# Head-stacked products in the chunked RWKV-7 scan of an encoder trunk

**Profile.** One profiled execution on the slowest core, in us unless ns is written; L12 is line 12 of the kernel. 1 busy time (PEld: TensorE's weight loads), 2 busy tenths in 40 slices (PEclk: granted clock), 3 DMA queues, 4 the chain that ended last, 5 costly groups with the idle time before them and its releaser, 6 DMA issues.

```text
span 1668.3 us, 36359 instructions; the slowest of 8 cores (1650.9 to 1668.3 us)
## 1 busy us (share of the span) xinstructions
PE 1515.5 (91%) x13392; PEld 974.3 (58%) x13392; DVE 752.3 (45%) x1401; ACT 606.0 (36%) x1281; POOL 430.9 (26%) x700
## 2 busy tenths in 40 slices
PE   7999998799998899999999999999998879888966
PEld 4443343576443356666666667665467546677956
DVE  2099942503122554565556565432172334434822
ACT  3154426423252333434343354332124212224752
POOL 2167620340001353334443334320120111100200
PEclk9999887799999999999999998999999989898977
DMA  6222210221421212121112121111434412234432
GB/s 178 80 81 69 64 51 25 79 74 63 151 64 45 75 53 57 35 50 47 46 31 54 44 53 20 33 50 39 172 110 139 124 55 77 77 116 154 153 98 90
DMA packets 102627, 128.26 MB, mean 77 GB/s; under 512 B 73307, under 2 KB 77019, under 8 KB 101406
## 3 DMA queue, kind: packets, MB, share of 16 engines
q1 hardware_dynamic: 102454, 125.93, 25.3%
HBM read 116.31 MB, written 9.60 MB: 75 GB/s over the span
## 4 chain that ended last, share of the span: by engine, by line
PE 75%; issue 9%; DVE 8%; ACT 7%; DMA 1%; POOL 0%; DVEq 0%; ACTq 0%; SPq 0%; POOLq 0%
PE ps L547 30%; PE ps L870 14%; PE ps L622 4%; PE ps L606 3%; PE ps L650 3%; PE ps L571 3%; PE ps L892 3%; PE ps L712 2%; PE ps L668 2%; PE ps L746 1%; PE ps L701 1%; PE ps L594 1%; PE ps L849 1%; PE ps L639 1%; DVE ps L1657 1%
## 5 line engine op out<-in xcount | busy, mean ns | idle before, releaser
L547 PE MATMUL ps<-xn,ring 128*128 128x512 f32 x1168 | 567.8, 629 | 6.8 <-ACT z_in L1072 6.0
L547 PEld LDWEIGHTS ps<-xn,ring 128*128 128x128 f32 x1168 | 219.4, 198 | 256.6 <-issue 253.5
L1657 DVE SCALAR_TENSOR_TENSOR ps<-z_pad,apar,ps 128x512 f32<-128x512 f32 (+1 forms) x240 | 121.8, 594 | 0.2 <-issue 0.2
L547 PE MATMUL ps<-loc_n,ring 128*128 128x134 f32 x768 | 108.4, 299 | 3.1 <-DVE loc_n L1566 1.8
L547 PEld LDWEIGHTS ps<-loc_n,ring 128*128 128x128 f32 x768 | 101.4, 207 | 9.5 <-issue 8.9
L1446 POOL TENSOR_TENSOR z_pool<-z_pool,z_tap 128x512 f32<-128x512 f32 (+1 forms) x80 | 89.9, 1124 | 18.2 <-POOL z_pool L1446 14.8
L1456 POOL TENSOR_TENSOR na_bm<-na_bias,na_mask 67x2048 f32<-67x2048 f32 x8 | 37.1, 4633 | 214.6 <-DVE scores L1580 113.2
L1425 POOL TENSOR_SCALAR memn<-memr,gain 128x256 f32<-128x256 f32 x32 | 32.3, 1028 | 206.6 <-PE ps L668 109.3
L701 PE MATMUL ps<-square,exps 67*128 67x67 f32 (+1 forms) x224 | 28.2, 270 | 55.0 <-DVE exps L1595 27.7
L1183 ACT ACTIVATE z_tap<-z_pad,apar 128x512 f32<-128x512 f32 (+1 forms) x112 | 66.5, 628 | 31.4 <-POOL z_pool L1446 25.7
L622 PE MATMUL ps<-br,ring 128*128 128x512 f32 (+1 forms) x256 | 76.6, 444 | 0.0
(11 more groups left out here) (210 smaller groups left out, 2740.2 us busy)
## 6 DMA issues: line engine op xcount, KB each, us to landing
ring<-in_w_a SPq DMA_DIRECT2D x56, 512.0 KB, 3.9
ring<-in_w_b SPq DMA_DIRECT2D x37, 512.0 KB, 3.3
ring<-in_w_c SPq DMA_DIRECT2D x36, 512.0 KB, 3.6
ring<-in_w_out SPq DMA_DIRECT2D x16, 640.0 KB, 4.5
ring<-in_w_out SPq DMA_DIRECT2D x20, 512.0 KB, 3.6
ring<-in_w_mem SPq DMA_DIRECT2D x16, 512.0 KB, 3.8
spill_l<-ab SPq DMA_DIRECT2D x32, 128.0 KB, 2.5
inv_t<-spill_x SPq DMA_DIRECT2D x32, 128.0 KB, 2.9
```

What stands on the lines that cost most here:

```text
L547: ins = mm(ps[:, n % 2, 0:w], ring[:, n % RING, k * P:(k + 1) * P], src[:, k, 0:w], start=k == 0, stop=k == KD - 1)
L1657: v_.go(conv_taps[c % 2], stt(new, at(c), tap(c), old, ALU.mult, ALU.add))
```

**Timings so far.**

- time, median of 3 runs: 1658.05 us
- the profiled execution's own time, and its span: 1669.83 us, 1668.3 us (core 4)
- spans of the 8 cores: 1650.9 to 1668.3 us
- granted TensorE clock, mean of each core: 0.939 to 0.955
- busy, TensorE / weight loads / VectorE / ScalarE / GpSimd: 1515.5 / 974.3 / 752.3 / 606.0 / 430.9 us
- chain of work that ended last: TensorE 75%, VectorE 8%, ScalarE 7%
- scan products, line 870, on that chain: 14%

**Computes.**

```python
def wkv_scan(r, w, kk, b, v, k, reverse):
    """S_t = S_{t-1}(diag(w_t) - kk_t^T b_t) + v_t^T k_t ; y_t = S_t r_t. Inputs (B,T,H,N)."""
    def step(S, inp):
        r_t, w_t, kk_t, b_t, v_t, k_t = inp
        sa = jnp.einsum('bhvk,bhk->bhv', S, kk_t)
        S = S * w_t[:, :, None, :] - sa[..., None] * b_t[:, :, None, :] + v_t[..., None] * k_t[:, :, None, :]
        return S, jnp.einsum('bhvk,bhk->bhv', S, r_t)
    S0 = jnp.zeros((bsz, nh, n, n), jnp.float32)
    _, ys = lax.scan(step, S0, xs, reverse=reverse)
...
for d in range(2):
    kk = k * kg
    kk = kk * lax.rsqrt(jnp.maximum(jnp.sum(kk * kk, -1, keepdims=True), 1e-24))
    k_eff = k * (1.0 + (a - 1.0) * ka)
    wkv.append(wkv_scan(r, decay, kk, kk * a, v, k_eff, d == 1))
```

**Change tried.** The strict and inclusive pairs of a chunk are formed by one product with 128 stationary columns (both factors side by side), per head, into bank 4 + head; the buffer pk holds the key-side rows of a head on one half of the partitions and its value-side rows on the other. Transposed factors (bk_t) and values with the solved residual (vu) are stacked in the same way, so that outputs and states take one 128-row product where they took two 64-row products. Turns go head by head, some across the halves. The part of the residual that needs no state is formed for the whole work ahead of the chain, and VectorE adds the state's part. The levels' mask is multiplied in after the product, by VectorE, and no longer by GpSimd ahead of it. ScalarE copies by halves of the partitions. The slot tables change with the steps.

```diff
-PE_AT = (("ass", "a", "ag", "app", "a", "gppp", "as", "app", "ap", "app", "ap", "ap"),
...
+PE_AT = (("ass", "ap", "agp", "pp", "ap", "gaap", "aas", "pp", "ap", "ap", "ap", "ap"),
...
+        pk = sb("pk", 3, 2, 2, QUAD, P, stack=wkv)
+        bk_t, vu = (sb(n, 2, 2, 2, QUAD, C, stack=wkv) for n in ("bk_t", "vu"))
+        inv_t = sb("inv_t", 2, 2, QUAD, C, stack=wkv)
+        inv, prod_4, prod_5 = (sb(n, 2, QUAD, C, stack=wkv) for n in ("inv", "prod_4", "prod_5"))
+        rhs = sb("rhs", 2, 2, QUAD, C, stack=wkv)
...
+        def turned(n, what):
+
+            return 7 * n + {"av": 2, "ke": 4, "xv": 6, "w": 7}[what]
+
+        def residuals(g, m):
+
+            return 8 * g + 2 * m - 2 * (g // QUADS + 1)
...
-                    def pairs(g, n, d):
-
+                    def rows_(h):
+                        return slice(64 * h, 64 * h + 64)
+
+                    def pairs(g, d, h):
+
+                        q, r, out = g // QUADS, rows_(h), ps[:, 4 + h, :]
+                        pe.wait_ge(prepared, (part_no(q, d) + 1) * FINAL)
+                        if d:
+                            pe.wait_ge(q_masked, 4 * g + h + 1)
+                        elif g:
+                            pe.wait_ge(q_turned, turned(g - 1, "w" if h else "xv"))
                         for c in range(QUAD):
                             first = 256 * (g % QUADS) + c * C
-                            ins = heads(ps[:, 4, c * P:(c + 1) * P].rearrange("p (x t) -> p x t", x=2),
-                                        tokens((av, ke)[n], 2, g, d, c), ar[:, (g // QUADS) % 3, d, :, first:first + C],
-                                        start=True, stop=True)
+                            ins = mm(out[:, c * P:(c + 1) * P].rearrange("p (x t) -> p x t", x=2),
+                                     avke[r, q % 2, d, QUAD * (g % QUADS) + c, :, :], ar[r, q % 3, d, :, first:first + C], start=True, stop=True)
                         ins.then_inc(q_pairs, 1)
 
-                    def turn(at, g, d, rows):
+                    def factors(g, d, x):
+
+                        return lambda c: avke[:, (g // QUADS) % 2, d, QUAD * (g % QUADS) + c, x, :]
+
+                    def turn(bank_, at, h, to, rows):
 
                         for c in range(QUAD):
-                            for h in range(2):
-                                r = slice(64 * h, 64 * h + 64)
-                                ins = mm(ps[r, 4, at + c * C:at + (c + 1) * C], tokens(rows, 2, g, d, c)[r], ident[r, r],
-                                         start=True, stop=True)
+                            ins = mm(ps[rows_(to), bank_, at + c * C:at + (c + 1) * C], rows(c)[rows_(h)],
+                                     ident[rows_(h), rows_(h)], start=True, stop=True)
                         return ins
...
+                                pe.wait_ge(q_masked, 4 * n + 3)
                                 for d in range(2):
-                                    pe.wait_ge(*((q_turned, 3 * n + 1) if d else (q_masked, 4 * n + 2)))
-                                    turn(0, n, d, av)
-                                    turn(QUAD * C, n, d, ke).then_inc(q_turn, 1)
-                                    yield
+                                    for h in range(2):
+                                        ins = turn(4, d * QUAD * C, h, h, factors(n, d, h))
+                                ins.then_inc(q_turn, 1)
+                                yield
+                                pe.wait_ge(q_masked, 4 * n + 4)
+                                if n:
+                                    pe.wait_ge(i_x, 4 * n)
                                 for d in range(2):
-                                    pe.wait_ge(*((q_masked, 4 * n + 3) if d else (q_turned, 3 * n + 2)))
-                                    pairs(n, 1, d)
-                                    yield
-                                pe.wait_ge(q_masked, 4 * n + 4)
+                                    for h in range(2):
+                                        ins = turn(5, d * QUAD * C, h, 1 - h, factors(n, d, 1 - h))
+                                ins.then_inc(q_turn, 1)
+                                yield
+                                pe.wait_ge(q_turned, turned(n, "av"))
                                 for d in range(2):
-                                    ins = turn(d * QUAD * C, n, d, xv)
+                                    for h in range(2):
+                                        ins = turn(4, d * QUAD * C, h, 1 - h, lambda c: tokens(xv, 2, n, d, c))
+                                ins.then_inc(q_turn, 1)
+                                yield
+                                pe.wait_ge(q_turned, turned(n, "xv"))
+                                for d in range(2):
+                                    for c in range(QUAD):
+                                        at = (d * QUAD + c) * C
+                                        for h in range(2):
+                                            other = rows_(1 - h)
+                                            ins = mm(ps[rows_(h), 5, at:at + C], pk[other, n % 3, h, d, c, 0:C],
+                                                     vu[other, n % 2, h, d, c, :], start=True, stop=True)
                                 ins.then_inc(q_turn, 1)
                                 yield
                             for d in range(2):
-                                if n + 1 < WORKS:
-                                    lt_pairs(n + 1, d)
-                                yield
+                                for h in range(2):
+                                    if n + 1 < WORKS:
+                                        pairs(n + 1, d, h)
+                                    yield
...
-                            heads(out, vt[:, now, d, m, :], ak[:, now, d, m, C:P], start=first_chunk(g, m), stop=False)
-                            heads(out, unew[:, d, m, :], ab[:, g % 3, d, m, C:P], start=False, stop=True).then_inc(c_y, 1)
+                            for h in range(2):
+                                ins = mm(out[rows_(h)], vu[:, now, h, d, m, :], pk[:, g % 3, h, d, m, C:P],
+                                         start=first_chunk(g, m), stop=True)
+                            ins.then_inc(c_y, 1)
 
                         def bank(d, n):
                             return ps[:, 2 + d, n * C:(n + 1) * C]
 
                         for m in range(QUAD):
-                            for d in range(2):
-                                if first_chunk(g, m):
-                                    pe.wait_ge(q_turned, 3 * g + 3)
-                                    if g:
-                                        pe.wait_ge(c_yt, 2 * g)
-                                else:
+                            if not first_chunk(g, m):
+                                for d in range(2):
                                     pe.wait_ge(c_st, states_before(g, m) - 1 + d)
                                     if m == 0:
-                                        pe.wait_ge(q_turned, 3 * g + 3)
                                         pe.wait_ge(c_yt, 2 * g)
-                                    heads(bank(d, 0), tokens(dx, 3, g, d, m), state[:, d, m % 2, :], start=True, stop=False)
-                                heads(bank(d, 0), ak[:, now, d, m, 0:C], vt[:, now, d, m, :], start=first_chunk(g, m), stop=True)\
-                                    .then_inc(c_r, 1)
+                                    heads(bank(d, 0), tokens(dx, 3, g, d, m), state[:, d, m % 2, :], start=True, stop=True).then_inc(c_r, 1)
                             gap(3 * m)
                             if m == 0:
                                 pe.wait_ge(i_x, 4 * g + 4)
                             for d in range(2):
-                                pe.wait_ge(c_rt, 8 * g + 2 * m + d + 1)
+                                if first_chunk(g, m):
+                                    pe.wait_ge(q_turned, turned(g, "w"))
+                                    if g:
+                                        pe.wait_ge(c_yt, 2 * g)
+                                else:
+                                    pe.wait_ge(c_rt, residuals(g, m) + d + 1)
                                 if m:
                                     outputs(d, m - 1)
-                                heads(bank(d, 1), inv_t[:, now, d, m, :], rhs[:, d, m, :], start=True, stop=True).then_inc(c_u, 1)
+                                heads(bank(d, 1), inv_t[:, now, d, m, :], rhs[:, now, d, m, :], start=True, stop=True).then_inc(c_u, 1)
                             gap(3 * m + 1)
                             for d in range(2):
-                                pe.wait_ge(c_ut, 8 * g + 2 * m + d + 1)
+                                pe.wait_ge(c_ut, 2 * (8 * g + 2 * m + d + 1))
                                 if m == QUAD - 1:
                                     outputs(d, m)
                                 if not last_chunk(g, m):
```

(125 more changed lines are left out.)

65 lines of the change are left out of this document (26 added, 39 removed).

**Effect.** New time over old: 1.0412, so slower.

The kernel became slower: 1728.03 us (median of 4 runs), ratio to the kernel before 1.0412, 95% interval [1.0336, 1.0488]. The profiled execution took 1723.6 us; the spans of its cores are 1704.1 to 1722.1 us, their granted clock 0.931 to 0.947. The medians lie 70 us apart and the two profiled executions 54 us; what follows accounts for the 54.

The account below looks back on a forecast made before the run. TensorE was taken to bound the kernel; its streamed terms summed to plus 1.1 us per work, plus 18 us over the scan, of which a few might return: 1669 us expected, 8 in 10 between 1628 and 1708.

Parts of the forecast that it names:

- latencies on the other engines matter little: Scan: TensorE is busy 97.28 of 100 us, VectorE 54.84 and ScalarE 41.67, so TensorE's streaming sets the time.
- the clock stays at full speed: Scan: TensorE's busy share from 700 to 800 us was read at full clock; the sum has no clock term.
- A dozen changes of array shape per work: Outputs go 64 rows, 128 rows, 64 rows: a dozen new changes at about 0.05 us, plus 0.6 us per work.
- Turns (transposes by a product with the identity) plus 2.2 us per work: Four turns in a row in one quadrant: 96 instructions per work at 0.055 us instead of 0.032, plus 2.2 us.
- Pairs of factors unchanged: Pairs fall from 32 products to 16 per work, each alone on its half of rows; streamed time stays 3.4 us.
- Chain couples (a product for either head) minus 2.7 us: Chain falls from 60 couples to 37 per work, if two 64-column halves on 128 rows overlap: minus 2.7 us.
- state-free residual plus 1.0: The residual part needing no state adds 8 couples per work, plus 1.0 us.
- The strongest way to the other side: TensorE paced by instructions at 0.03 us: 93 fewer save 2.8 us per work, ending at 1613 us; over 2% faster: 0.16.

**Why the prediction was wrong.**

The prediction summed what TensorE streams (plus 18 us over the scan), took 11 us net, and held that waits for other engines matter little: 1669 us, and between 1628 and 1708. The direction was right, but the kernel took 1728.03 us, 4.1% more than before [3.4%, 4.9%]. About 56 us of it lie in the scan's stage on one core (core 2, 617.4 to 673.5 us), and that alone is outside the range.

**The main cause has two parts.** The smaller is TensorE's own work: weighted by the granted clock, it grew by 24 us (593 to 617). The larger, 32 us, is time that TensorE lost around waits for VectorE: 15 us of idle time (24.5 to 39.8 us) and 17 us of lower clock behind it (1.00 to 0.97 on average).

**That latencies on the other engines matter little, as TensorE was busy 97 of 100 us and VectorE 55: wrong, and the step that failed.** The share of busy time said nothing of how late VectorE may be. With the kernel before and 41 us more of VectorE work in the scan (its masks done twice), the stage took 25.3 us more with the same TensorE program: 16.4 idle, 8.9 busy, most of it (7) at a lower clock. The change adds 54 us of VectorE there. Waits of TensorE in the stage (us in total, times, longest): before, all that VectorE ended and those for the residual's copy on ScalarE:

```profile
PE ps L870 <- DVE inv L1839: 5.2, 8, 0.7
PE ps L870 <- DVE ak L1809: 1.4, 3, 0.5
PE ps L870 <- ACT rhs L1324: 1.3, 3, 0.9
PE ps L870 <- DVE ab L1809: 1.0, 2, 0.8
```

After, the four longest that VectorE ended:

```profile
PE ps L897 <- DVE pk L1830: 10.3, 9, 3.1
PE ps L876 <- DVE rhs L1890: 8.1, 9, 4.2
PE ps L922 <- DVE inv L1870: 5.3, 6, 1.4
PE ps L993 <- DVE rhs L1890: 3.5, 3, 1.5
```

All waits ended by VectorE come to 7.6 us before and 32.3 after; those ended by ScalarE fell from 16.4 to 6.6. The masks of the pairs (pk; ak and ab before) cost 10.3 us where they cost 2.4, and the residual add (rhs), which the change moves from a ScalarE copy to VectorE, 11.6 where the copy cost 1.3. With the masks done twice in the kernel before, the waits ended by VectorE rose to 24.5 us.

The residual add is on the chain from state to state, and it stands behind the preparation's steps in VectorE's program order. The timeline of the kernel after, core 2, shows it (idle time before an entry and its releaser in brackets):

```profile
1044.13 1.21 ACT L1337 ACTIVATE vu<-ps 64x512 f32<-64x512 f32 x2 [1.70 <-PE ps L908]
1045.36 1.28 ACT L1312 ACT_TABLE_LOAD   x1
1046.65 0.63 ACT L1312 ACTIVATE sg<-sg 128x512 f32<-128x512 f32 x1
1047.38 0.63 ACT L1313 ACTIVATE sg<-sg 128x512 f32<-128x512 f32 x1
1048.11 0.75 DVE L1787 SCALAR_TENSOR_TENSOR xk<-xk,bpar,sg 128x512 f32<-128x512 f32 x1 [4.47 <-ACT sg L1313]
1049.03 0.36 DVE L1890 TENSOR_TENSOR rhs<-ps,rhs 128x64 f32<-128x64 f32 x2 [0.17 <-DVE xk L1787]
...
1049.40 0.33 PE L876 MATMUL ps<-ar,state 64*64 64x64 f32 x4 [4.25 <-DVE rhs L1890]
```

ScalarE copies the turned values in two halves, loads a table and takes a logarithm and an exponential. VectorE waits 4.47 us for them with the key normalisation, and the two residual adds, 0.36 us together, stand behind it; TensorE idles 4.25 us. This is the longest case: most such waits of VectorE were about 3.1 us, and most of those that reached TensorE left it idle 0.60 us. Over the stage VectorE waited 0.7 us for that ScalarE step before, and 50.0 after:

```profile
DVE kk L1767 <- ACT sg L1280: 0.7, 1, 0.7
```

```profile
DVE xk L1787 <- ACT sg L1313: 50.0, 15, 6.7
```

How much of the idle time goes away with the residual add back on ScalarE, or with other slot tables, was not tried. So the runs show that more VectorE work alone brings idle time and clock loss of this size, and which of VectorE's steps holds TensorE up is read from the trace.

**That the clock stays at full speed, which the sum took as given: wrong.** It stood at 0.50 for 34 us of the stage, in six stretches that each followed a wait of TensorE for VectorE, and that cost 17 us. Doubling VectorE's masks in the kernel before was enough to bring on two such stretches.

**A dozen changes of array shape per work at 0.05 us, 0.6 us in all: more than five times too small.** A work is one of the scan's 16 rounds of four chunks. The trace holds 671 changes of stationary shape in the stage, 324 before: 22 more per work. Putting equal shapes side by side among the output products took out 128 of them and 19.5 us of TensorE's work, 0.15 us each; if all 347 new ones cost as much, they cost about 50 us, and by the sum below rather 43. No measured change between 64 and 128 rows stood behind the 0.05. The Trainium skill (TensorEngine Tiling (Array Packing), Tiling Modes) says that a change of tiling mode drains the engine. This case's traces fit that with a price: 0.145 to 0.15 us between 64 and 128 rows at 64 columns.

**Turns (transposes by a product with the identity) plus 2.2 us per work, since four lone products sit in one quadrant: right in kind, nearly twice too large.** In the kernel before, this order alone made the scan 17.6 us longer, 1.1 us per work; in the kernel after, the alternating order took 17.6 us off. 32 turn instructions take 1.46 us, 0.046 each. The 0.055 came from products with 67 stationary and 256 moving columns.

**Pairs of factors unchanged, since half as many products each run alone: too high by 13 us.** They took 63.1 us before and 49.9 after, changes of shape around them included; by the price of the instructions alone it is 0.6 us per work less (sixteen in 1.64 us where two steps took 0.97 each). The recorded sum had 3.4 us per work for both, but four steps of 0.97 us are 3.9.

**Chain couples (a product for either head) minus 2.7 us, if two 64-column halves on 128 rows overlap; state-free residual plus 1.0: right by the price of a product.** Eight 128-row instructions took 0.24 us apart from the change of shape, and the residual's 32 about 1.0. But with the changes of shape the chain and the residual together take 10 us more than before, where the prediction had 18 less.

With these sizes the sum is 1.1 + 3.3 - 0.6 - 2.7 + 1.0 = 2.1 us per work, 34 us over the scan, against 24 measured as work. It closes with 0.12 us instead of 0.15 for each of the 22 changes, so some of them cost less than those that the grouping took out. The recorded 18 us also came near the 24, but by luck: it had the turns 15 us too high, the pairs 13 too high, and chain, levels and the layer's other products together 35 too low.

**The strongest way to the other side, TensorE paced by instructions and 45 us saved: excluded.** The stage has 1,471 matmul instructions fewer (9,073 to 7,602), and TensorE's work grew.

**What to carry to other kernels.**

Count changes of array shape before merging small products into larger ones: 23 couples saved per work (2.7 us) were paid for by 22 more changes of shape (2.7 to 3.3 us). Where an engine is 97% busy, still ask of every step moved onto a dependency chain what stands ahead of it in its new engine's program order; here an add of 0.2 us stood up to 4 us behind a step that has nothing to do with it. Idle time on TensorE can cost more than itself: here 15 us of it came with 17 us of lower clock, so read busy time together with the clock.

**What the runs showed of the hardware.**

Changing between 64-row and 128-row stationary operands of 64 columns cost 0.15 us (128 changes removed) and 0.145 us (from the starts in the timeline), more than a couple of products of 64 columns (0.117 us). Four products in a row in one quadrant ran at 0.046 us per instruction, alternating quadrants at 0.032. With VectorE's masks doubled and TensorE's program unchanged, 16 us more idle time in a scan of 617 us came with a granted clock of 0.99 on average and two stretches at 0.50, where the kernel before had 1.00 throughout the scan on this core.
